# An encoder layer with PEER experts: routing of the gathered token blocks between the one-hot groups, part of their dot products beside the last up products, gathered v products from the first expert chunk

## The chip, the cores and the metric

One core of one Trainium2 chip. TensorE (PE; PEld is its weight load), VectorE (DVE), ScalarE (ACT), GpSimd (POOL) and SyncE (SP) each run their own instruction stream and wait for one another by semaphores; 16 DMA engines move the data. The metric is the device time of one execution in microseconds (us), the median of the runs.

## What is computed

One bidirectional encoder layer on 1024 tokens of width 1024, in float32. The change touches only the last sub-layer (PEER): 8 heads of product keys over 128 x 128 single-neuron experts. For each token and head the 16 best experts are picked from two lists of 16, their scores go through a softmax, and the output is a gated sum of expert rows:

```python
cand = s_top[..., 0, :, None] + s_top[..., 1, None, :]
best, sel = lax.top_k(cand, PEER_TOPK)
idx = jnp.take_along_axis(cand_idx, sel, axis=-1)
g = jax.nn.softmax(best, axis=-1)
def block(args):
    xb, ib, gb = args
    u = exp_u[ib]
    a = jax.nn.gelu(jnp.einsum('td,ted->te', xb, u)) * gb
    return jnp.einsum('te,ted->td', a, exp_v[ib])
```

Each token uses 128 of the 16384 experts (8 heads x 16).

## The kernel before

The 1024 tokens are eight blocks of 128. The first four (`ND`) are **dense**: all 16384 experts are computed for these 512 tokens as matrix products, 128 experts (a **chunk**) at a time, and a dense matrix of weights, zero where an expert wasn't chosen, multiplies the result. The last four (`NG`) are **gathered**: for each of the 128 slots of a token an indirect DMA fetches the expert's u row and v row from memory.

`up_and_lists` (L1630) runs two things at a time. The up products: for each of 128 chunks (`C`), SP loads the weights into `u_raw` (L1708), ACT rounds them to a high part (`split`, L1858), POOL subtracts to get the low part (L1735), PE multiplies in 8 row tiles ("pieces") of three products each (`piece`, L379 to L381 by way of `product3`), ACT applies the GELU (`chunk`, L1866) and stores it (L1868). All buffers of this path are double: `chunk(j)` ends with `split(j + 2)`. The lists: for each dense block DVE picks the experts (`routing`, from L1750), PE transposes the picks (L1945), DVE makes tables of them (`tables`), and then come 16 groups (`GROUPS`) of 8 tokens. In a group ACT computes key distances (`apart`, L1886), DVE turns them and the weights into one-hot factors (L1837, L1838, L1841), PE multiplies them (L1963, L1964) and ACT empties the result into `stage` (L1904), which SP stores (L1712). A dense block has 16 chunks (`PER_BLOCK`): 6 of them (`AHEAD`) run while DVE routes, the other ten are cut into 5 pieces a group (`UNITS`), ahead of that group's one-hot products in PE's order. In ACT's order a group is: empty its two halves, make the distances of the group after next, then the GELU of a chunk that ended in it and the split of the chunk two later. The remaining 64 chunks (from `LATE`) are the late part, where DVE routes the four gathered blocks; their lists (`expert_at`, `expert_of`, `weight_of`) are ready before the stage ends.

`experts` (L1976) then runs over the 128 chunks of v. SP loads the chunk's dense weights (`g`), its GELU values (`h`) and its v rows; DVE multiplies `g` by `h` (L2154), ACT and DVE split both factors (L2089, L2091, L2162, L2166), PE multiplies two chunks to a pair, and DVE adds the products to `y` (L2143). Beside it the gathered blocks: POOL issues four u fetches a chunk (`fetch_u`, L2061) into a ring of four rows, DVE makes one dot product of each (`dot`, L2136), and after 32 chunks (`SEG`) the 128 dots of a block give its gates. From chunk 32 on POOL issues four v fetches a chunk too (`fetch_v`, L2071, a ring of two slots), and PE adds the gated v rows (`mix`, L2204) between its pair's tiles. As the gates of block b exist after chunk 32(b + 1), the v products of the last block come after the last chunk, with nothing beside them; then ACT copies the row out (`row_out`, L2095).

The order of each engine's work is written out by hand; an engine does it strictly in that order.

Of the kernel before, what the change touches and what calls it, by code (L numbers as in the profile page):

```python
# [26 lines left out]
P = 128  # L27
# [20 lines left out]
ND = 4  # L48
NG = TB - ND

# [4 lines left out]
class Layer:  # L55
# [24 lines left out]
    def build(self):  # L80
        nc = self.nc
        with self.ctx:
# [23 lines left out]
            with ExitStack() as acts:  # L106
# [15 lines left out]
                with ExitStack() as mixing:  # L122
# [12 lines left out]
                         for name, dt in (("expert_at", U32), ("expert_of", U32), ("weight_of", F32))]  # L135
                self.route(hi, lo, lists)
# [1493 lines left out]
    def up_and_lists(self, vals, idxs, h2_hi, h2_lo, expert_at, expert_of, weight_of):  # L1630
# [16 lines left out]
        PER_BLOCK = 16  # L1647
# [23 lines left out]
        hid = [ps[:, s] for s in range(2)]  # L1671

        u_hi = [h2_hi[:, 2 * s:2 * s + 2, HALF:T] for s in range(2)]
        u_lo = [h2_lo[:, 2 * s:2 * s + 2, HALF:T] for s in range(2)]
        with ExitStack() as c:
# [20 lines left out]
            gelu = self.sb(c, "sc_gelu_t", [P, 2, HALF])  # L1696
            with nc.Block() as block:
                @block.sync
                def _(sp):
# [28 lines left out]
                @block.gpsimd  # L1728
                def _(pool):
                    pool.iota(iota16[:], [[1, TOPK]], base=0, channel_multiplier=0, allow_small_or_imprecise_dtypes=True).then_inc(iotas, 1)  # L1730
                    pool.iota(key_of[:], [[1, KEYS]], base=0, channel_multiplier=0, allow_small_or_imprecise_dtypes=True).then_inc(iotas, 1)
                    for j in range(C):
                        s = j % 2
                        pool.wait_ge(u_hi_done, j + 1)
                        pool.tensor_tensor(u_lo[s], u_raw[:, s].rearrange("p (h n) -> p h n", h=2), u_hi[s].bitcast(F32), ALU.subtract).then_inc(u_split, 1)  # L1735

                @block.vector
                def _(dve):
# [11 lines left out]
                    def routing(b):  # L1750
# [3 lines left out]
                        all_so_far()  # L1754
                        do(dve.tensor_tensor(cand[:], val[:, :, 0].unsqueeze(3).to_broadcast(shape), val[:, :, 1].unsqueeze(2).to_broadcast(shape), ALU.add))
                        all_so_far()
                        cflat = [cand[:, h].rearrange("p a b -> p (a b)") for h in range(HEADS)]
                        for h in range(HEADS):
                            do(dve.max(best[:, h, 0:8], cflat[h]))
                        all_so_far()  # L1760
                        for h in range(HEADS):
                            do(dve.match_replace(cand2[:, h], best[:, h, 0:8], cflat[h], LOWEST))
                        for h in range(HEADS):
                            do(dve.max_index(pos[:, h, 0:8], best[:, h, 0:8], cflat[h]))
                        all_so_far()
                        for h in range(HEADS):
                            do(dve.max(best[:, h, 8:16], cand2[:, h]))
                        all_so_far()

                        if b:  # L1770

                            dve.wait_ge(turned, b)
                        weight = picks[:, 2].rearrange("p (h k) -> p h k", k=TOPK)
                        dve.tensor_tensor(weight, best[:], best[:, :, 0:1].to_broadcast([P, HEADS, TOPK]), ALU.subtract).then_inc(exp_in, 1)
                        for h in range(HEADS):
                            do(dve.max_index(pos[:, h, 8:16], best[:, h, 8:16], cand2[:, h]))
                        all_so_far()
                        pflat = pos[:].rearrange("p h k -> p (h k)")
                        do(dve.tensor_single_scalar(pos_i[:, 0], pflat, 4, ALU.logical_shift_right))
                        do(dve.tensor_single_scalar(pos_i[:, 1], pflat, 15, ALU.bitwise_and))  # L1780
                        all_so_far()
                        do(dve.tensor_copy(pos_h[:], pos_i[:]))
                        all_so_far()
# [8 lines left out]
                        for side in range(2):  # L1792
                            do(dve.tensor_tensor(eq, pos_h[:, side].unsqueeze(2).to_broadcast([P, SEL, TOPK]),
                                                 iota16[:].unsqueeze(1).to_broadcast([P, SEL, TOPK]), ALU.is_equal))
                            all_so_far()
# [3 lines left out]
                        dve.wait_ge(exp_out, b + 1)  # L1799
                        do(dve.tensor_reduce(norm[:, 0], weight, AXX, ALU.add))  # L1800
                        all_so_far()
                        do(dve.reciprocal(norm[:, 1], norm[:, 0]))
                        all_so_far()
                        to = weight if b < ND else weight_of[:, b - ND].rearrange("p (h k) -> p h k", k=TOPK)
                        made = dve.tensor_tensor(to, weight, norm[:, 1].unsqueeze(2).to_broadcast([P, HEADS, TOPK]), ALU.mult)
                        if b < ND:
                            made.then_inc(chosen, 1)
                            return
                        g = b - ND
                        do(made)  # L1810
                        dve.scalar_tensor_tensor(picks[:, 0], picks[:, 0], float(KEYS), picks[:, 1], ALU.mult, ALU.add).then_inc(chosen, 1)
                        dve.wait_ge(chosen, b + 1)
                        do(dve.tensor_copy(expert_at[:, g], picks[:, 0]))
                        dve.wait_ge(turned, b + 1)
                        dve.tensor_copy(expert_of[:, g], ps[:, 2 + g % 2, 0:P]).then_inc(listed, 1)

                    def tables(b):
                        dve.wait_ge(turned, b + 1)
# [9 lines left out]
                        for q in range(GROUPS):  # L1828
# [5 lines left out]
                            for i in range(GROUP):  # L1834
# [7 lines left out]
                                              0.0, None, ALU.is_equal).then_inc(onehots, 1)  # L1842

                        dve.wait_ge(onehots, (b + 1) * GROUPS)
                    dve.wait_ge(iotas, 2)
# [5 lines left out]
                    dve.wait_ge(listed, NG)  # L1851

                @block.scalar
                def _(act):
# [20 lines left out]
                    def exponentials(b):  # L1875
                        act.wait_ge(exp_in, b + 1)
# [11 lines left out]
                    for b in range(ND):  # L1888
# [3 lines left out]
                        exponentials(b)  # L1892
# [8 lines left out]
                        for q in range(GROUPS):  # L1901
# [10 lines left out]
                    for b in range(ND, TB):  # L1912
                        j = LATE + (b - ND) * 8
                        for i in range(4):
                            chunk(j + i)
                        exponentials(b)
                        for i in range(4, 8):
                            chunk(j + i)
                    for j in range(LATE + 8 * NG, C):
# [3 lines left out]
                def _(pe):  # L1923
# [12 lines left out]
                    for b in range(ND):  # L1936
# [3 lines left out]
                        pe.wait_ge(chosen, b + 1)  # L1940
# [25 lines left out]
                    for b in range(ND, TB):  # L1966
                        for i in range(8):
                            for k in range(KT):
                                piece(LATE + (b - ND) * 8 + i, k)
                        pe.wait_ge(chosen, b + 1)  # L1970
                        pe.transpose(ps[:, 2 + b % 2, 0:P], picks[:, 0], self.ident[:]).then_inc(turned, 1)
                    for j in range(LATE + 8 * NG, C):
# [3 lines left out]
    def experts(self, y, expert_at, expert_of, weight_of):  # L1976
# [8 lines left out]
        DOTS = P // SEG  # L1985
        LANES = 4
# [24 lines left out]
        with ExitStack() as c:  # L2011
# [10 lines left out]
            dots = self.sb(c, "ex_dots", [P, 2, P])  # L2022
# [7 lines left out]
            with nc.Block() as block:  # L2030
                @block.sync
                def _(sp):
                    for s in range(2):
                        sp.dma_start(rows[:, s], self.h2_scr[s]).then_inc(rows_loaded[s], 16)
                    for j in range(C):
                        s = j % 2
                        if j % SEG == 0 and 1 <= j // SEG and j // SEG + 1 < NG:

                            s2 = j // SEG + 1
                            sp.wait_ge(dotted, P * (s2 - 1))  # L2040
                            sp.dma_start(rows[:, s2 % 2], self.h2_scr[s2]).then_inc(rows_loaded[s2 % 2], 16)
# [10 lines left out]
                def _(pool):  # L2052
# [3 lines left out]
                    def fetch_u(n):  # L2056
                        r = n % U_RING
                        if n >= U_RING:

                            pool.wait_ge(dotted, n - U_RING + 1)  # L2060
# [12 lines left out]
                    for j in range(C):  # L2073
                        for i in range(DOTS):
                            fetch_u(j * DOTS + i)
                        if j >= SEG:
                            fetch_v(j - SEG)
                    for m in range(C - SEG, C):
                        fetch_v(m)

                @block.scalar
                def _(act):
# [19 lines left out]
                    def gates_curve(b):  # L2102
                        act.wait_ge(dotted, P * (b + 1))
# [11 lines left out]
                    for j in range(C):  # L2115
                        if j and j % SEG == 0:
                            gates_curve(j // SEG - 1)
# [175 lines left out]
```

## Time and profile before

| what | us |
|---|---|
| median of 3 runs | 5246.27 (5245.39 to 5250.2) |
| the profiled execution | 5240.31 |
| its span, first to last instruction | 5238.7 |
| up products and lists | about 2365 to 3322 of the span |
| expert products and gathers | about 3326 to 5190 of the span |

The mean granted TensorE clock of the span is 0.869 of 2.4 GHz. Over the whole span PE is busy for 75%, DVE 56%, ACT 29% and POOL 29%; these averages hide that each stage has its own limit, so the stage is read first, then in it what an engine waited for.

How to read the rows: a line of instructions names the kernel's line, the engine, the operation, what it writes and reads, and the shape; in square brackets stands how long the engine had been idle and what released it. A row of a stretch gives each engine's busy time in it (with its number of instructions), the granted TensorE clock (PEclk), the mean busy share of the 16 DMA engines, and their rate.

### The profile page before, as it was taken

The page shows a single profiled execution, that of the slowest core. Times are in us where ns is not written, and L with a number is a line of the kernel's source. Part 1 is how long each engine was busy: PE and PEld are TensorE (multiplying, and loading weights), DVE is VectorE, ACT ScalarE, POOL GpSimd, SP SyncE. Part 2 cuts the span into 40 slices and gives each one's busy share as a digit, 9 for nine tenths or more (in the row PEclk, how much of TensorE's full clock was granted, in tenths as well). Part 3 has the DMA queues.
Part 4 walks back from the last instruction along what each step waited for, and adds up shares of the span by engine and source line. Part 5 has one row for each costly group of instructions (what it writes and reads, how often), then busy time and mean ns, then how long its engine had stood idle before and what let it go on. Part 6 is the DMA issues. An engine that isn't in the chain of part 4 may idle for free. (4 is left out here: it accounts for less than half of the span.)

```text
span 5238.7 us, 51173 instructions
## 1 busy us (share of the span) xinstructions
PE 3932.2 (75%) x17580; PEld 2817.8 (54%) x17580; DVE 2948.3 (56%) x5772; ACT 1494.8 (29%) x2141; POOL 1543.4 (29%) x1206
## 2 busy tenths in 40 slices
PE   2899997798858875987788899677666666666643
PEld 1666664677746754875666688555334334333300
DVE  5566675013343313777777680599666666666602
ACT  3444443333322123115656533111111111111100
POOL 0000000000010000002222244444767667777653
PEclk9899997899978986998889999888888888888876
DMA  3000000778833254102444444699999999999986
GB/s 123 19 27 22 18 20 7 238 251 286 297 134 110 77 206 155 49 24 97 151 147 155 152 147 146 248 337 339 387 381 381 377 378 379 388 387 382 343 309 241
DMA packets 381115, 1088.57 MB, mean 208 GB/s; under 512 B 35712, under 2 KB 101632, under 8 KB 377728
## 3 DMA queue, kind: packets, MB, share of 16 engines
q0 software_dynamic: 153216, 566.30, 28.6%
q1 hardware_dynamic: 184512, 400.40, 22.3%
q10 hardware_dynamic: 43200, 119.56, 6.0%
q8 instruction: 96, 1.57, 0.1%
q14 instruction: 91, 0.75, 0.0%
HBM read 920.44 MB, written 165.68 MB: 207 GB/s over the span
## 5 line engine op out<-in xcount | busy, mean ns | idle before, releaser
L379 PE MATMUL psum<-act_hi,v_hi 128*128 128x512 f32 x1024 | 491.4, 480 | 533.1 <-DVE v_lo L2166 418.9
L2136 DVE CUSTOM_DVE_ANT_0 ex_u_rows<-ex_u_rows,ex_rows 128x1024 f32<-128x1024 f32 x512 | 622.5, 1216 | 400.6 <-DMA ex_u_rows<-u_rows_scratch,expert_at 400.5
L2071 POOL DMA_INDIRECT ex_v_rows<-peer_v_dram,expert_of x512 | 602.0, 1176 | 352.3 <-PE psum L2204 213.9
L2061 POOL DMA_INDIRECT ex_u_rows<-u_rows_scratch,expert_at x512 | 586.4, 1145 | 323.7 <-DVE ex_dots L2136 197.1
L379 PEld LDWEIGHTS psum<-act_hi,v_hi 128*128 128x128 f32 x1024 | 223.4, 218 | 795.8 <-issue 581.5
L379 PE MATMUL psum<-in_hi 128*128 128x512 f32 x1024 | 428.1, 418 | 119.5 <-POOL in_lo L1735 119.0
L1735 POOL TENSOR_TENSOR in_lo<-sc_u_raw,in_hi 128x1024 fp32r<-128x1024 f32 x128 | 312.2, 2439 | 637.9 <-ACT in_hi L1858 637.9
L2089 ACT ACTIVATE act_hi<-g 128x512 fp32r<-128x512 f32 x128 | 80.8, 631 | 1382.7 <-DVE g L2154 1354.3
L380 PE MATMUL psum<-act_lo,v_hi 128*128 128x512 f32 x1024 | 451.3, 441 | 0.0
L381 PE MATMUL psum<-act_hi,v_lo 128*128 128x512 f32 x1024 | 447.8, 437 | 0.0
L1033 POOL DMA_DIRECT2D gates_ada<-w_adaT_dram x16 | 8.7, 542 | 1429.7 <-PEq L518 934.3
L380 PE MATMUL psum<-in_lo,in_hi 128*128 128x512 f32 x1024 | 413.8, 404 | 0.0
L381 PE MATMUL psum<-in_hi,in_lo 128*128 128x512 f32 x1024 | 413.7, 404 | 0.0
L2204 PE MATMUL psum<-ex_v_rows,ex_spread 128*32 128x512 f32 x2048 | 300.8, 676 | 124.4 <-DMA ex_v_rows<-peer_v_dram,expert_of 124.4
L2143 DVE TENSOR_TENSOR y<-y,psum 128x512 f32<-128x512 f32 x512 | 346.8, 678 | 7.1 <-PE psum L381 7.1
L379 PEld LDWEIGHTS psum<-in_hi 128*128 128x128 f32 x1024 | 202.5, 198 | 176.4 <-POOL in_lo L1735 137.1
L1837 DVE TENSOR_SCALAR sc_w_hi<-sc_key_of,sc_key_pair,sc_weight_parts 128x128 f16<-128x128 f16 x512 | 198.4, 387 | 118.0 <-PE psum L1964 117.7
L381 PEld LDWEIGHTS psum<-act_hi,v_lo 128*128 128x128 f32 x1024 | 223.1, 218 | 55.9
L380 PEld LDWEIGHTS psum<-act_lo,v_hi 128*128 128x128 f32 x1024 | 225.9, 221 | 39.1
L379 PE MATMUL psum<-in_hi,front_w_hi_t 128*128 128x512 f32 x512 | 215.0, 420 | 15.4 <-DVE front_w_lo_t L476 15.4
L381 PEld LDWEIGHTS psum<-in_hi,in_lo 128*128 128x128 f32 x1024 | 201.4, 197 | 45.0
L380 PEld LDWEIGHTS psum<-in_lo,in_hi 128*128 128x128 f32 x1024 | 202.7, 198 | 39.3
(339 smaller groups left out, 8127.3 us busy)
## 6 DMA issues: line engine op xcount, KB each, us to landing
sc_u_raw<-peer_uT_dram SPq DMA_DIRECT2D x128, 512.0 KB, 3.3
v_raw<-peer_v_dram SPq DMA_DIRECT2D x128, 512.0 KB
front_r_in<-peer_uT_dram SPq DMA_DIRECT2D x96, 512.0 KB, 4.5
u_rows_scratch<-front_r_out ACTq DMA_DIRECT2D x96, 512.0 KB, 3.8
hidden_scratch<-sc_gelu_t ACTq DMA_DIRECT2D x128, 256.0 KB, 2.5
route_scratch<-sc_stage SPq DMA_DIRECT2D x32, 1024.0 KB
g<-route_scratch SPq DMA_DIRECT2D x128, 256.0 KB
h<-hidden_scratch SPq DMA_DIRECT2D x128, 256.0 KB
```

The source lines that it names most:

```text
L379: pe.matmul(out, w_hi, x_hi, start=start, stop=False)
L380: pe.matmul(out, w_hi, x_lo, start=False, stop=False)
L381: return pe.matmul(out, w_lo, x_hi, start=False, stop=stop)
L1033: pool.dma_start(ada[:, s], a["w_adaT"][:, bass.ds(at[s], 2), :]).then_inc(ada_loaded[s], 16)
L1735: pool.tensor_tensor(u_lo[s], u_raw[:, s].rearrange("p (h n) -> p h n", h=2), u_hi[s].bitcast(F32), ALU.subtract).then_inc(u_split, 1)
L1837: dve.tensor_scalar(w_hi[:, s, i], key_of[:], at_first, parts[:, 0, t:t + 1], ALU.is_equal, ALU.mult)
L2061: pool.indirect_dma_start(u_rows[:, r], None, every_u, bass.IndirectOffsetOnAxis(ap=expert_at[:, n // P, n % P:n % P + 1], axis=0)).then_i ...
L2071: pool.indirect_dma_start(v_rows[:, r * LANES + lane], None, every_v, bass.IndirectOffsetOnAxis(ap=expert_of[:, m // 32, t:t + 1], axis=0) ...
L2089: act.activation(act_hi[:, ring], g[:, s], ACT.Copy).then_inc(a_hi_done, 1)
L2136: dve.tensor_tensor_reduce(out=u_rows[:, r], in0=u_rows[:, r], in1=rows[:, b % 2], scale=1.0, scalar=0.0, op0=ALU.mult, op1=ALU.add, accum ...
L2143: dve.tensor_tensor(to, to, ps[:, n % 4], ALU.add).then_inc(added, 1)
L2204: last = pe.matmul(ps[lane * 32:(lane + 1) * 32, 4 + half], spread[:, first:first + 32], v_rows[:, r * LANES + lane, half * HALF:(half + 1 ...
```

## The change

- `up_and_lists`: `PER_BLOCK` goes from 16 to 20, so a dense block carries 20 chunks, 6 ahead and 14 in its groups (`UNITS` 7), and the late part has 48 chunks. `routing` is cut into parts: a dense block's parts 0 to 9 run in one go as before; those of the gathered block with the same number run one after each group of `tables`, with the exponential on ACT in group 4 and the transpose on PE after group 11.
- 144 u fetches (`EARLY_DOTS`) and their dots move from `experts` into the late part, three a chunk; POOL issues them ahead of that chunk's low part. The ring of four rows and the token rows lie in the buffers of the routing and the one-hots (`cand`, `cand2`, `away`, `second`); `dots` lives over both stages.
- `experts`: the first block's gates exist at the start, so `fetch_v` and `mix` run from chunk 0 with chunk j's own index; the other 368 u fetches and dots run in the first 92 chunks. The v products after the last chunk go. Half of `y` is no longer zeroed, and the other half only after the first gates.

```diff
-        PER_BLOCK = 16
+        PER_BLOCK = 20
+        TAIL = C - LATE
+        PER_CHUNK = EARLY_DOTS // TAIL
+        EXP_AT, CHOSEN_AT, TURN_AT, LIST_AT = 4, 9, 11, 14
...
+                        if b == ND:
+                            for g in range(2):
+                                sp.dma_start(rows[g], self.h2_scr[g]).then_inc(rows_loaded[g], 16)
...
                     for j in range(C):
                         s = j % 2
+                        if j >= LATE:
+                            if j == LATE:
+                                pool.wait_ge(listed, NG)
+                            for i in range(PER_CHUNK):
+                                fetch_u((j - LATE) * PER_CHUNK + i)
                         pool.wait_ge(u_hi_done, j + 1)
...
                             dve.tensor_scalar(second[:, s].rearrange("k g n -> k (g n)"), away[:, s].rearrange("k g n -> k (g n)"),
                                               0.0, None, ALU.is_equal).then_inc(onehots, 1)
+                            routing(2 * b + 1, q)
...
                     for b in range(ND):
-                        routing(b)
+                        for part in range(CHOSEN_AT + 1):
+                            routing(2 * b, part)
                         tables(b)
-                    for b in range(ND, TB):
-                        routing(b)
                     dve.wait_ge(listed, NG)
+                    for n in range(EARLY_DOTS):
+                        dot(n)
...
+                            if q == EXP_AT:
+                                exponentials(2 * b + 1)
                             if UNITS * (q + 1) >= KT * (made + 1 - AHEAD):
                                 chunk(j + made)
                                 made += 1
...
+                            if q == TURN_AT:
+                                pe.wait_ge(chosen, 2 * b + 2)
+                                if b >= 2:
+                                    pe.wait_ge(listed, b - 1)
+                                pe.transpose(ps[:, 2 + b % 2, 0:P], picks[:, 0], self.ident[:]).then_inc(turned, 1)
...
# experts
+        DOT_CHUNKS = (NG * P - EARLY_DOTS) // DOTS
...
                     for j in range(C):
-                        for i in range(DOTS):
-                            fetch_u(j * DOTS + i)
-                        if j >= SEG:
-                            fetch_v(j - SEG)
-                    for m in range(C - SEG, C):
-                        fetch_v(m)
+                        if j < DOT_CHUNKS:
+                            for i in range(DOTS):
+                                fetch_u(EARLY_DOTS + j * DOTS + i)
+                        fetch_v(j)
...
-                        if j and j % SEG == 0:
-                            gates(j // SEG - 1)
+                        if j % SEG == 0:
+                            gates(j // SEG)
+                        if j == 0:
+                            dve.memset(y[:, :, 0:HALF], 0.0).then_inc(zeroed, 1)
...
                     for pair in range(C // 2):
-                        m = 2 * pair - SEG
-                        if m >= 0 and m % 32 == 0:
-                            turn_gates(m // 32)
-                            if m:
-                                turn_row(m // 32 - 1)
+                        m = 2 * pair
+                        if m % SEG == 0:
+                            turn_gates(m // SEG)
...
-                    turn_gates(NG - 1)
-                    turn_row(NG - 2)
-                    for m in range(C - SEG, C):
-                        mix(m, 0)
-                        mix(m, 1)
                     turn_row(NG - 1)
```

## Rows read from the trace of the kernel before

**Rows 1.** Busy time by stretch, us (instructions); one-hot block, late chunks twice, experts twice

```profile
core 0: us, PE busy (x) PEld busy (x) DVE busy (x) ACT busy (x) POOL busy (x), PEclk, DMA share, GB/s
2521.00:2669.00 148.00, 117.95 (x644) 93.15 (x643) 111.97 (x358) 94.35 (x195) 38.65 (x16) 0.90 0.44 143
...
2970.00:3148.00 178.00, 176.57 (x774) 143.99 (x773) 137.56 (x304) 64.59 (x76) 81.04 (x32) 1.00 0.58 190
3148.00:3322.00 174.00, 173.52 (x766) 143.39 (x764) 0.00 (x0) 51.84 (x63) 74.30 (x31) 1.00 0.40 138
3340.00:3640.00 300.00, 213.62 (x744) 159.32 (x744) 292.54 (x472) 49.95 (x64) 137.67 (x131) 0.85 0.92 330
...
4100.00:4540.00 440.00, 296.87 (x1289) 170.43 (x1289) 302.27 (x484) 53.01 (x68) 305.55 (x254) 0.84 0.99 381
```

**Rows 2.** Timeline of one turn in a one-hot block: start, duration, instruction [idle before]

```profile
2583.78 1.99 ACT L1904 ACTIVATE sc_stage<-psum 128x512 f32<-128x512 f32 x2 [4.63 <-PE psum L1964]
...
2588.85 1.06 ACT L1858 ACTIVATE in_hi<-sc_u_raw 128x1024 fp32r<-128x1024 f32 x1 [0.40 <-ACT sc_gelu_t L1866]
...
2589.98 2.34 POOL L1735 TENSOR_TENSOR in_lo<-sc_u_raw,in_hi 128x1024 fp32r<-128x1024 f32 x1 [12.41 <-ACT in_hi L1858]
...
2592.37 0.79 PE L379 MATMUL psum<-in_hi 128*128 128x512 f32 x1 [5.39 <-POOL in_lo L1735]
...
2594.94 1.03 ACT L1904 ACTIVATE sc_stage<-psum 128x512 f32<-128x512 f32 x1 [5.03 <-PE psum L1964]
```

**Rows 3.** Timeline of ACT, same block: groups 1, 9, 11 and 15 emptied

```profile
2568.99 2.01 ACT L1904 ACTIVATE sc_stage<-psum 128x512 f32<-128x512 f32 x2 [0.20 <-PE psum L1964]
...
2626.30 1.07 ACT L1904 ACTIVATE sc_stage<-psum 128x512 f32<-128x512 f32 x1 [0.18 <-PE psum L1964]
...
2639.82 1.07 ACT L1904 ACTIVATE sc_stage<-psum 128x512 f32<-128x512 f32 x1 [3.38 <-PE psum L1964]
...
2666.80 1.06 ACT L1904 ACTIVATE sc_stage<-psum 128x512 f32<-128x512 f32 x1 [0.48 <-PE psum L1964]
```

**Rows 4.** Groups by line, 2970 to 3322: busy us, mean ns, idle before

```profile
L1735 POOL TENSOR_TENSOR in_lo<-sc_u_raw,in_hi 128x1024 fp32r<-128x1024 f32 x63 | 155.3, 2466 | 190.8 <-ACT in_hi L1858 190.8
...
L1877 ACT ACT_TABLE_LOAD x4 | 5.1, 1283 | 0.1
L1866 ACT ACT_TABLE_LOAD x4 | 5.1, 1283 | 0.1
L1774 DVE TENSOR_TENSOR sc_picks<-sc_best 128x128 f32<-128x128 f32 x4 | 3.7, 927 | 0.1
...
L1877 ACT ACTIVATE sc_picks<-sc_picks 128x128 f32<-128x128 f32 x4 | 1.2, 311 | 0.0
```

**Rows 5.** Groups by line of DVE in the one-hot blocks, 2365 to 2970

```profile
L1774 DVE TENSOR_TENSOR sc_picks<-sc_best 128x128 f32<-128x128 f32 x4 | 1.2, 292 | 0.1
```

**Rows 6.** Timeline of ACT: GELU of chunk 63 and of chunk 127

```profile
2968.92 0.63 ACT L1866 ACTIVATE sc_gelu_t<-psum 128x512 f32<-128x512 f32 x1
...
3321.56 0.60 ACT L1866 ACTIVATE sc_gelu_t<-psum 128x512 f32<-128x512 f32 x1 [4.84 <-PE psum L381]
```

**Rows 7.** Timeline, experts: DVE begins chunks 0, 31 and 127; the last row copied

```profile
3338.43 0.63 DVE L2154 SCALAR_TENSOR_TENSOR g<-g,h 128x512 f32<-128x512 f32 x1
...
3625.65 0.68 DVE L2154 SCALAR_TENSOR_TENSOR g<-g,h 128x512 f32<-128x512 f32 x1
...
4942.94 0.68 DVE L2154 SCALAR_TENSOR_TENSOR g<-g,h 128x512 f32<-128x512 f32 x1
...
5187.65 1.02 ACT L2095 ACTIVATE ex_row<-psum 128x1024 f32<-128x1024 f32 x1 [214.12 <-PE psum L2204]
```

**Rows 8.** Groups by line in the experts' full-DMA stretch, 4100 to 4540

```profile
L2136 DVE CUSTOM_DVE_ANT_0 ex_u_rows<-ex_u_rows,ex_rows 128x1024 f32<-128x1024 f32 x129 | 156.9, 1216 | 143.1 <-DMA ex_u_rows<-u_rows_scratch,expert_at 143.1
L2061 POOL DMA_INDIRECT ex_u_rows<-u_rows_scratch,expert_at x128 | 146.8, 1147 | 49.4 <-issue 37.2 <-DVE ex_dots L2136 12.2
...
L2204 PE MATMUL psum<-ex_v_rows,ex_spread 128*32 128x512 f32 x512 | 70.1, 620 | 0.0
```

More of the change, by code:

```diff
@@ L49 @@
 NG = TB - ND
+EARLY_DOTS = 144
 Q0, K0, V0, ZU0, ZV0, GA0, GG0 = 0, 8, 16, 24, 32, 40, 48
@@ L135, in build @@
                          for name, dt in (("expert_at", U32), ("expert_of", U32), ("weight_of", F32))]
+                lists.append(far.enter_context(nc.sbuf_tensor("dots", [P, 2, P], F32, side="right")))
                 self.route(hi, lo, lists)
@@ L1671, in up_and_lists @@
         hid = [ps[:, s] for s in range(2)]
+        U_RING = 4
+        TAIL = C - LATE
+        PER_CHUNK = EARLY_DOTS // TAIL
+        EXP_AT, CHOSEN_AT, TURN_AT, LIST_AT = 4, 9, 11, 14
+        rows_loaded = [self.sem(f"sc_rows_loaded{s}") for s in range(2)]
+        u_got = [self.sem(f"sc_u_got{r}") for r in range(U_RING)]
+        dotted = self.sem("sc_dotted")
         u_hi = [h2_hi[:, 2 * s:2 * s + 2, HALF:T] for s in range(2)]
@@ L1696, in up_and_lists @@
             gelu = self.sb(c, "sc_gelu_t", [P, 2, HALF])
+            rows = [w[:].rearrange("k s g n -> k (s g n)").bitcast(F32) for w in (away, second)]
+            flat_cand = (cand[:].rearrange("p h a b -> p (h a b)"), cand2[:].rearrange("p h c -> p (h c)"))
+            u_rows = [flat_cand[r // 2][:, r % 2 * D:(r % 2 + 1) * D] for r in range(U_RING)]
             with nc.Block() as block:
@@ L1748, in all_so_far, with routing @@
                             dve.wait_ge(chain, n[0])
-                    def routing(b):
+                    def routing(n, part):
+                        b = n // 2 if n % 2 == 0 else ND + n // 2
+                        g = b - ND
                         shape = [P, HEADS, TOPK, TOPK]
@@ L1806, in routing @@
[L1806 to L1814, printed above, removed]
@@ L1911, in _ @@
                         assert made == PER_BLOCK
[L1912 to L1919, printed above, removed]
+                    for j in range(LATE, C):
                         chunk(j)
@@ L1965, in _, with experts @@
                                 last.then_inc(matrices, 1)
[L1966 to L1972, printed above, removed]
+                            if q == TURN_AT:
[3 more added lines that the diff above has]
+                                pe.transpose(ps[:, 2 + b % 2, 0:P], picks[:, 0], self.ident[:]).then_inc(turned, 1)
+                    for j in range(LATE, C):
                         for k in range(KT):
                             piece(j, k)
-    def experts(self, y, expert_at, expert_of, weight_of):
+    def experts(self, y, expert_at, expert_of, weight_of, dots):
         nc, a, ps = self.nc, self.a, self.psum
@@ L2032, in _ @@
                 def _(sp):
-                    for s in range(2):
-                        sp.dma_start(rows[:, s], self.h2_scr[s]).then_inc(rows_loaded[s], 16)
+                    for g2 in range(1, 3):
+                        sp.dma_start(rows[:, g2 % 2], self.h2_scr[g2]).then_inc(rows_loaded[g2 % 2], 16)
                     for j in range(C):
                         s = j % 2
[L2037 to L2041, printed above, removed]
+                        if j == SEG:
+                            sp.wait_ge(dotted, 2 * P - EARLY_DOTS)
+                            sp.dma_start(rows[:, 1], self.h2_scr[3]).then_inc(rows_loaded[1], 16)
                         if j >= 2:
@@ L2155, in _ @@
                         tiles = range(4 * (j % 2), 4 * (j % 2) + 4)
+                        next_dots = range(EARLY_DOTS + j * DOTS, EARLY_DOTS + (j + 1) * DOTS) if j < DOT_CHUNKS else range(0)
                         if j == 2:
-                            dve.wait_ge(zeroed, 1)
+                            dve.wait_ge(zeroed, 2)
                         if j >= 2:
                             add(j // 2 - 1, tiles[0:1])
-                        dot(j * DOTS)
+                        for n in next_dots[0:1]:
+                            dot(n)
                         dve.wait_ge(a_hi_done, j + 1)
```

161 lines of the change are left out of this document (99 added, 62 removed).

## The prediction

> **What bounds the kernel now.** I read the table by stage first, because the change touches only two stages: the up products with the routing lists (2365 to 3322 us) and the expert products with the gathers (3326 to 5190 us). [rows 1] show three different limits. In a one-hot block (2521 to 2669) no engine is full: PE is busy 118 of 148 us, DVE 112, the DMA share is 0.44. In the late chunks (2970 to 3322) PE is full at granted clock 1.00, and DVE routes the gathered blocks beside it for nothing, 137.6 us for four, or 34.4 us each. In the expert stage the first quarter is DVE's (292.5 of 300 us), and from 3640 on the DMA engines are full: share 0.99 at 381 GB/s.
>
> Next I read the timeline to see what holds a one-hot block. [rows 2] follow one turn: ACT starts to empty a group's matrices at 2583.78, makes the next distances, runs the GELU of the chunk that ended in this group, and only then splits the chunk two later (2588.85); POOL makes its low part at 2589.98, and PE, idle for 5.39 us, starts on it at 2592.37. From emptying to the first product that needs it is 8.59 us, always in this order. PE must then finish that chunk's pieces in the next group before it can do that group's one-hot products, which ACT empties at 2594.94. So a group whose pieces reach into a chunk not yet split costs 8.59 us and those pieces, whatever the engines' busy shares say.
>
> **Part 1: chunks and routing in the blocks.** A block goes from 16 chunks to 20, with the six ahead unchanged, so a group carries 7 pieces (up products of one of a chunk's 8 row tiles) where it had 5, and 14 of 16 groups end a chunk where 10 did. Counting pieces, 7 to a group and 8 to a chunk, groups 2 to 6 reach 5, 4, 3, 2 and 1 pieces into the unsplit chunk, and groups 10 to 14 do the same again. The spacing with 1 piece is 11.16 us [rows 2]; with 4 it is 14.79 us from 2568.99 to 2583.78 and 13.52 us from 2626.30 to 2639.82, mean 14.15 [rows 2, 3]. One piece more is thus 1.0 us (PE runs at the 1.2 GHz level right after such a stall: its first products of [rows 2] take 0.79 us). Five such groups cost 15.1 + 14.15 + 13.2 + 12.2 + 11.2 = 65.8 us. Of the other five spacings between group 1 and group 15, two are ACT's own round (2583.78 to the end of the split at 2589.91, 6.1 us), one is a chain of 8.59 us that began a group earlier and a whole group (7.7), one is PE's own 7 pieces and one-hots (5.7), the last is 6.1 again: together 25.6. The gathered block's exponential now stands in ACT's chain in group 4: two table loads of 1.28 us and 0.31 us [rows 4], 2.9. Sum 2 x 65.8 + 25.6 + 2.9 = 160 us, where the kernel before takes 97.8 (2568.99 to 2666.80) [rows 3]: +62 us a block. The first routing part delays the second group's one-hots by about 3.4 us (34.4 over ten parts), of which I take 3. That is +65 a block and +260 for four. The 16 chunks leave the late part, at 5.51 us each (2968.92 to 3321.56 over 64) [rows 6]: -88. **Net +172 us.** If PE kept 2.4 GHz through the stalls, a piece would be 0.68 us and the five groups 55.5, which takes 82 us off; at 1.2 GHz throughout it is some 10 more.
>
> DVE itself does not set the pace there: (112 - 34.4)/16 = 4.8 us a group of its own work [rows 1] and 3.4 of routing is 8.3, under every long spacing, and it may run a group ahead. The added transposes fall into PE's stalls, and no queue but DVE, ACT and PE is passed.
>
> **Part 2: 144 fetches and dots beside the last 48 chunks**, 3 to a chunk. No row shows a chunk with them, so I bound its period. From below: by the DMA engines, 0.40 x 5.51 = 2.2 us of today's traffic [rows 1, 6] and three fetches of 512 KB at 381 GB/s, 1.38 us each, is 6.3. By POOL: a fetch takes (146.8 + 37.2)/128 = 1.44 us beside working DVE [rows 8] and the low part 2.47 [rows 4], so 6.8 of it, and the low part that PE waits for is queued behind the fetches, which in turn wait for dots, since the ring holds four rows. I take 7.2, nearest to POOL's sum with its waits, and keep 6.3 to 8.3. That is 48 x (7.2 - 5.51) = +81. The last block's 8 MB of stage is stored in the first eight of these chunks: the share of 0.58 against 0.40 over 178 us [rows 1] is 32 us of DMA time, 4 a chunk, and 6.3 + 4 is 3.1 above 7.2, so +25 (0 if the queue spreads it). The first dots wait for the token rows, which SP can load only after the last group: +5. **Net +111 us.** PE's idle gaps of 1.7 us a chunk are new; today's late chunks have none.
>
> What the row shows of the port: the 128x128 subtraction at L1774 takes 0.29 us in the blocks [rows 5] and 0.93 us in the late part, where POOL's low parts run against it [rows 4]. The Trainium skill (SBUF — State Buffer, section "Who interferes with whom") says that a DVE instruction with two SBUF inputs and a GpSimd one that reads SBUF shut each other out for a whole instruction; a dot has two such inputs, so this rule speaks against dots beside low parts, and by it a low part could wait for a whole dot. The trace agrees in kind; what it would do to this sum stands among the rivals.
>
> **Part 3: the expert stage.** Two changes pull against each other. The products with gathered v rows start with the first chunk, so the tail with gathers alone (4942.94 to 5187.65 [rows 7], 244.7 us of which some 27 remain for the last pair) goes, 218 us. But chunks of the first quarter then carry eight fetches and run at the full-DMA period of 13.72 us (3625.65 to 4942.94 over 96) instead of 9.27 (3338.43 to 3625.65 over 31) [rows 7]: 32 x 4.45 = 142 back. By itself that step is worth only some 75 us, as the bytes are the same. The 144 early fetches then leave 368 for the first 92 chunks, and the last 36 have four fetches and 1 MB: 3.15 MB at 381 GB/s is 8.3 us; DVE would need 302.3/32.1 - 4 x 1.22 = 4.5 us [rows 1, 8], PE 5.51 for its 24 products and 2.2 for the 16 small ones (70.1 over 32) [rows 8]. I take 8.8, as the DMA share does not reach 1 where nothing else waits for it; between 8.3 and 9.8. Sum: 92 x 13.72 + 35 x 8.8 + 27 = 1597 against 1849 before (3338.43 to 5187.65), and 3 less for half of y's memset. **Net -255 us** (-275 to -218). The gates that now stand ahead of the first chunk are two small instructions under the first loads.
>
> **The sum** is 172 + 111 - 255 = **+28 us**. The profiled execution took 5240.31 us with its span of 5238.7, and the median of the runs is 5246.27, 6 above; so 5268 on the profile's scale and **5274 us** on the median's. A difference of 0.2% (10.5 us) is about what a measurement of this kernel can tell.
>
> **Rivals.**
> (a) Faster: the late chunks take the fetches nearly for nothing. One mechanism: POOL issues three fetches in the 3 us that it idles today and the DMA engines (share 0.40) have the room, so the period is the DMA sum of 6.3 and the stage's store spreads. Then part 2 is +43 and the sum -40: 5206 us. For it: POOL's 74.3 of 174 us busy [rows 1]; against: its low part ends only just in time for PE even now. It decides at a period of 6.9 without the store's 25 us and at 6.4 with it.
> (b) Slower still: low parts and dots shut each other out, and the low part waits for a dot in nearly every chunk: POOL's sum 6.8 + 1.2 (a dot of [rows 8]) = 8.0. That is 48 x 0.8 = 38 more: 5312 us. By the page named above this is what happens; the row of L1774 shows the exclusion but with short instructions.
> (c) No change: part 2 near +80, or PE at 2.4 GHz for part of the stalls, and the three parts cancel: about 5246 us. In this case the change moves work from the gathers' tail into an ACT chain and gains nothing.
>
> **Chances.** Forecast 0.43, (a) 0.29, (b) 0.13, (c) 0.15. So faster 0.29, the same 0.15, slower 0.56. With so near a balance of three large terms the range has to take in both signs: 5190 (part 2 at its floor and part of the full-clock gain) to 5345 (case (b) and the expert stage at 9.8 us). The forecast's own range is 5258 to 5300.
>
> **What would show it.** After: four blocks of some 215 us each (ends of chunks 20, 40, 60, 80), with POOL's low part as the releaser of PE's stalls in groups 2 to 6 and 10 to 14; 48 late chunks of 7.2 us, the first eight near 10, PE's clock below 1.00 there; experts with period 13.7 to chunk 92, then 8.8, and no tail. Wrong if a block stays near 175 us, if the late chunks stay under 6.5 us, or if the expert stage's first 92 chunks run under 13.3 us.

## The result, and the profile after

The changed kernel takes 5283.8 us (median of 8 runs, 5277.1 to 5296.6), the kernel before 5250.8 beside it: a ratio of 1.0056 with a 95% interval of 1.0039 to 1.0073. It is slower by 33 us, and the prediction was 5274. The profiled execution has a span of 5278.8 us, 40.1 more than before. Where those 40 us come from, by stage:

| stage | before, us | after, us | difference | forecast |
|---|---|---|---|---|
| one-hot blocks, and the 16 chunks that left the late part | 605 + 16 x 5.51 | 883 | +190 | +172 |
| the last 48 chunks | 48 x 5.51 | 359.9 | +95 | +111 |
| gap to the first expert chunk, and the expert products | 16.3 + 1849.2 | 12.2 + 1608.1 | -245 | -255 |

The busy time by stretch, which answers to [rows 1] (length of the stretch, then PE, PEld, DVE, ACT and POOL, each in us with its instructions, then granted TensorE clock, DMA share, GB/s): a one-hot block, the late chunks, the experts with dots, the experts without.

```profile
2596.00:2815.00 219.00, 152.26 (x742) 118.98 (x740) 133.69 (x437) 104.58 (x207) 51.21 (x21) 0.83 0.34 112
...
3330.00:3607.00 277.00, 225.86 (x930) 174.54 (x928) 161.09 (x230) 62.02 (x76) 238.68 (x151) 0.98 0.91 321
...
4100.00:4540.00 440.00, 297.08 (x1289) 171.62 (x1289) 301.81 (x481) 53.37 (x69) 316.33 (x257) 0.84 1.00 382
...
4870.00:5200.00 330.00, 284.63 (x1389) 168.26 (x1389) 183.93 (x257) 57.76 (x74) 151.14 (x139) 0.96 0.92 335
```

In the block no engine is full, as before, but now PE (the first of the five engines) is idle for 67 of 219 us, and the granted clock is 0.83 instead of 0.90. In the late chunks POOL (the last of the five) is busy for 86% of the time, and PE for 82% where it was 99%.

The turn of a one-hot block, which answers to [rows 2]; start, duration, instruction, idle time before it and its releaser:

```profile
2643.85 1.96 ACT L1961 ACTIVATE sc_stage<-psum 128x512 f32<-128x512 f32 x2 [3.29 <-PE psum L2016]
...
2648.89 1.06 ACT L1915 ACTIVATE in_hi<-sc_u_raw 128x1024 fp32r<-128x1024 f32 x1 [0.40 <-ACT sc_gelu_t L1923]
...
2650.03 2.35 POOL L1765 TENSOR_TENSOR in_lo<-sc_u_raw,in_hi 128x1024 fp32r<-128x1024 f32 x1 [18.37 <-ACT in_hi L1915]
...
2652.42 0.79 PE L381 MATMUL psum<-in_hi 128*128 128x512 f32 x1 [5.17 <-POOL in_lo L1765]
...
2658.87 2.01 ACT L1961 ACTIVATE sc_stage<-psum 128x512 f32<-128x512 f32 x2 [8.93 <-PE psum L2016]
```

From emptying to PE's first product it is 8.57 us again, and the group then has five pieces to go: a spacing of 15.0 us from group 1 to group 2. In the third block the spacings from group 1 to group 15 are 15.0, 13.7, 15.0, 15.5, 11.9, 6.0, 8.1, 5.8, 15.5, 14.0, 13.1, 12.4, 12.0 and 6.8 us, 164.8 together (forecast 160), with PE waiting for POOL's low part wherever the group reaches into an unsplit chunk.

The late part and the experts, which answer to [rows 6, 7]: GELU of chunk 79 and of chunk 127; DVE beginning expert chunks 0, 92 and 127; the last row copied.

```profile
3246.97 0.64 ACT L1923 ACTIVATE sc_gelu_t<-psum 128x512 f32<-128x512 f32 x1
...
3606.90 0.60 ACT L1923 ACTIVATE sc_gelu_t<-psum 128x512 f32<-128x512 f32 x1 [6.47 <-PE psum L383]
...
3619.69 0.63 DVE L2203 SCALAR_TENSOR_TENSOR g<-g,h 128x512 f32<-128x512 f32 x1
...
4880.31 0.68 DVE L2203 SCALAR_TENSOR_TENSOR g<-g,h 128x512 f32<-128x512 f32 x1
...
5203.68 0.68 DVE L2203 SCALAR_TENSOR_TENSOR g<-g,h 128x512 f32<-128x512 f32 x1
...
5227.78 1.02 ACT L2144 ACTIVATE ex_row<-psum 128x1024 f32<-128x1024 f32 x1 [21.74 <-PE psum L2258]
```

92 expert chunks with dots take 13.70 us each and the 35 behind them 9.24, and nothing but 24 us follows the last one. What a late chunk is made of is seen in POOL's timeline, one chunk long:

```profile
3405.45 1.76 POOL L1755 DMA_INDIRECT sc_cand<-u_rows_scratch,expert_at  x1 [0.16 <-issue]
3407.51 1.27 POOL L1755 DMA_INDIRECT sc_cand<-u_rows_scratch,expert_at  x1 [0.30 <-issue]
3409.09 0.94 POOL L1755 DMA_INDIRECT sc_cand<-u_rows_scratch,expert_at  x1 [0.30 <-issue]
3410.05 2.38 POOL L1765 TENSOR_TENSOR in_lo<-sc_u_raw,in_hi 128x1024 fp32r<-128x1024 f32 x1
```

POOL is hardly idle: three fetches, two of them longer than the 0.94 us of the third, and the low part, 7.1 us in all with the short gaps between. The groups by line of the same stretch (busy us, mean ns, idle before) show who pays:

```profile
L1755 POOL DMA_INDIRECT sc_cand<-u_rows_scratch,expert_at x113 | 149.5, 1323 | 32.0 <-issue 27.8 <-DVE dots L1898 4.2
L1898 DVE CUSTOM_DVE_ANT_0 sc_cand<-sc_cand,sc_away 128x1024 f32<-128x1024 f32 x99 | 139.1, 1418 | 99.1 <-DMA sc_cand<-u_rows_scratch,expert_at 98.3
L381 PE MATMUL psum<-in_hi 128*128 128x512 f32 x310 | 127.0, 410 | 51.0 <-POOL in_lo L1765 51.0
...
L1765 POOL TENSOR_TENSOR in_lo<-sc_u_raw,in_hi 128x1024 fp32r<-128x1024 f32 x38 | 90.3, 2375 | 0.7
```

PE waits 51 us for the low part, the low part waits for nothing, and fetches wait for dots for only 4.2 us in 277. Over the last 32 chunks (ends of the GELUs of chunks 95 and 127) the period is 7.23 us.

### The profile page after: what moved, and what is told of

It reads as the page before. It is cut to its first block and busy times, and to the rows that moved or that the text cites. A ratio compares the mean times of both kernels' runs of the same rounds, so it can differ in the third digit from the quotient of the medians.

```text
span 5278.8 us, 51193 instructions
## 1 busy us (share of the span) xinstructions
PE 3943.8 (75%) x17580; PEld 2823.3 (53%) x17580; DVE 2939.7 (56%) x5772; ACT 1495.1 (28%) x2141; POOL 1620.2 (31%) x1206
## 3 DMA queue, kind: packets, MB, share of 16 engines
q8 instruction: 96, 1.57, 0.1%
## 5 line engine op out<-in xcount | busy, mean ns | idle before, releaser
L2122 POOL DMA_INDIRECT ex_v_rows<-peer_v_dram,expert_of x512 | 636.5, 1243 | 418.8 <-PE psum L2258 281.7
L381 PE MATMUL psum<-in_hi 128*128 128x512 f32 x1024 | 454.8, 444 | 336.4 <-POOL in_lo L1765 336.4
L2183 DVE CUSTOM_DVE_ANT_0 ex_u_rows<-ex_u_rows,ex_rows 128x1024 f32<-128x1024 f32 x368 | 447.0, 1216 | 397.8 <-DMA ex_u_rows<-u_rows_scratch,expert_at 397.8
L2112 POOL DMA_INDIRECT ex_u_rows<-u_rows_scratch,expert_at x368 | 434.7, 1181 | 125.7 <-issue 111.3
L382 PE MATMUL psum<-act_lo,v_hi 128*128 128x512 f32 x1024 | 439.2, 429 | 0.0
L382 PE MATMUL psum<-in_lo,in_hi 128*128 128x512 f32 x1024 | 432.0, 422 | 0.0
L383 PE MATMUL psum<-in_hi,in_lo 128*128 128x512 f32 x1024 | 430.2, 420 | 0.0
L1883 DVE TENSOR_SCALAR sc_w_hi<-sc_key_of,sc_key_pair,sc_weight_parts 128x128 f16<-128x128 f16 x512 | 164.0, 320 | 271.0 <-PE psum L2016 270.9
L2258 PE MATMUL psum<-ex_v_rows,ex_spread 128*32 128x512 f32 x2048 | 276.2, 611 | 39.5 <-DMA ex_v_rows<-peer_v_dram,expert_of 39.5
L1898 DVE CUSTOM_DVE_ANT_0 sc_cand<-sc_cand,sc_away 128x1024 f32<-128x1024 f32 x128 | 182.9, 1446 | 152.3 <-DMA sc_cand<-u_rows_scratch,expert_at 130.3
```

Of the source, the lines that this page charges most:

```text
L381: pe.matmul(out, w_hi, x_hi, start=start, stop=False)
L382: pe.matmul(out, w_hi, x_lo, start=False, stop=False)
L383: return pe.matmul(out, w_lo, x_hi, start=False, stop=stop)
L1883: dve.tensor_scalar(w_hi[:, s, i], key_of[:], at_first, parts[:, 0, t:t + 1], ALU.is_equal, ALU.mult)
L1898: dve.tensor_tensor_reduce(out=u_rows[r], in0=u_rows[r], in1=rows[g], scale=1.0, scalar=0.0, op0=ALU.mult, op1=ALU.add, accum_out=dots[:, ...
L2112: pool.indirect_dma_start(u_rows[:, r], None, every_u, bass.IndirectOffsetOnAxis(ap=expert_at[:, n // P, n % P:n % P + 1], axis=0)).then_i ...
```

## The experiments

The theory is the prediction's: ACT's chain sets the blocks, POOL's sum the late chunks, the bytes the experts. The rivals for the blocks are the routing that DVE now does between the groups, and for the late chunks the DMA engines, the order of POOL's queue, and the ring of four rows. Each ratio is to runs of the kernel before that were made beside that run (5255 to 5261 us).

**GELU and split ahead of the emptying, changed kernel.**

```diff
                         for q in range(GROUPS):
+                            if UNITS * (q + 1) >= KT * (made + 1 - AHEAD):
+                                chunk(j + made)
+                                made += 1
                             for quad in (2 * q, 2 * q + 1):
...
-                            if UNITS * (q + 1) >= KT * (made + 1 - AHEAD):
-                                chunk(j + made)
-                                made += 1
```

> The changed kernel with one thing moved: in a one-hot group ACT does the GELU of the chunk that ended in it, and the split of the chunk two later, ahead of emptying the group's matrices and of the next distances, not behind them. Theory (ACT's chain of 8.6 us sets the spacing of the groups): the chain shrinks to some 4.5 us counted from the chunk's end, which PE's other chunk covers; what is late next is DVE in groups 0 to 9 (4.8 us of one-hots and 3.4 of routing, 8.3) and ACT's round of about 6.3 in the rest. A block goes from 218 us to about 172, four give -184: 5100 us. Rival (the routing that DVE does between the groups makes the blocks long): spacings of 12 to 15 us stay, blocks above 200 us, 5230 us or more.

It takes 5037.5 us, 0.958 of the kernel before (0.955 to 0.961): 246 us less than the changed kernel, where 184 were expected. The blocks fall from 218 to 155 us, and the fourth ends 253 us earlier; the late part and the experts give 8 back. ACT's timeline in the second block:

```profile
2599.74 0.58 ACT L1923 ACTIVATE sc_gelu_t<-psum 128x512 f32<-128x512 f32 x1
...
2600.72 1.06 ACT L1915 ACTIVATE in_hi<-sc_u_raw 128x1024 fp32r<-128x1024 f32 x1 [0.40 <-ACT sc_gelu_t L1923]
...
2602.62 2.03 ACT L1964 ACTIVATE sc_stage<-psum 128x512 f32<-128x512 f32 x2 [0.84 <-PE psum L2016]
...
2609.47 2.05 ACT L1964 ACTIVATE sc_stage<-psum 128x512 f32<-128x512 f32 x2 [0.69 <-PE psum L2016]
```

The split now starts before the emptying, and the spacing is 6.9 us. In the middle of that block, from 2577 to 2623, the longest waits of PE are for another engine (us, times, longest):

```profile
PE psum L2015 <- DVE sc_second L1887: 9.5, 5, 3.5
...
PE psum L381 <- POOL in_lo L1765: 0.2, 1, 0.2
```

From 2505 to 2623, DVE (the third engine of the row) is busy for 111.7 of 118.1 us:

```profile
2505.20:2623.30 118.10, 103.76 (x558) 83.00 (x556) 111.71 (x339) 77.59 (x148) 38.90 (x16) 0.96 0.54 176
```

So the chain was the bound, and DVE with its routing is what is late next, as expected; most of the spacings of groups 2 to 9 (6.1 to 9.2 us) are cheaper than the 8.3 I gave all of the first ten. The move also changes PE's clock, as the stalls go: in the third block PE's idle time falls from 66.7 to 20.1 us, and its busy time for the same products from 151.8 to 135.0 us, at a granted clock of 0.94 instead of 0.83. So about a quarter of the gain comes by way of the clock, which no run varied alone.

**The same move in the kernel before**, the same diff with 16 chunks a block.

> The kernel before with the same move on ACT, and 16 chunks a block as before. Theory: the groups from 1 to 15 take 97.8 us with the chain and some 15 x 5.5 = 80 without it; with four blocks some -75 us: 5175 us. Rival (PE's clock or DVE holds the groups there): within 10 us of 5250.

5158.0 us, a ratio of 0.981 (0.978 to 0.983), -97 us where -75 was expected: a block falls from 150 to 125 us. The chain was in the kernel before too.

**20 chunks a block and nothing else, kernel before.**

```diff
-        PER_BLOCK = 16
+        PER_BLOCK = 20
```

> The kernel before with 20 chunks in a block, 7 pieces to a group, and nothing else: the gathered blocks are still routed beside the late chunks, of which 48 are left. Theory: the chain alone lengthens a block by some 60 us (no routing part, no exponential in it), four make 240, less 88 for the 16 late chunks: +150, 5400 us. Rival (the routing in the groups is what costs): a block grows only by the four chunks' 22 us and the total stays at 5250 us.

5413.5 us, a ratio of 1.029 (1.026 to 1.033). The last three blocks take 211.6 us each with no routing in their groups, 62.0 more than before (149.6); the changed kernel's take 218.3. Groups 1 and 15 of the second block are emptied at

```profile
2643.18 1.07 ACT L1904 ACTIVATE sc_stage<-psum 128x512 f32<-128x512 f32 x1 [2.91 <-PE psum L1964]
...
2801.69 1.09 ACT L1904 ACTIVATE sc_stage<-psum 128x512 f32<-128x512 f32 x1 [2.99 <-PE psum L1964]
```

158.5 us apart, against 97.8 in [rows 3]. So the four chunks cost 62 us a block, and the routing, the exponential and the transpose that the change puts there another 6.6.

**Fetches without dots, changed kernel.** Two of the edited places:

```diff
                         if n >= U_RING:
-                            pool.wait_ge(dotted, n - U_RING + 1)
+                            pool.wait_ge(u_got[r], 16 * (n // U_RING))
...
-                    for n in range(EARLY_DOTS):
-                        dot(n)
+                    dve.memset(dots[:], 0.0).then_inc(dotted, 1)
```

> The changed kernel with the 144 early dots left out and their fetches kept; a fetch waits for the landing of the one four before it, and the gates of the first two gathered blocks are thus wrong. Theory (the late chunk is POOL's sum, and the fetches and the low part are stretched by dots on DVE): fetches fall from 1.3 us to 0.94 and 0.3 between them, 3 x 1.24 + 2.4 = 6.1, with the DMA sum at 6.3: a period of 6.3 to 6.5 instead of 7.2, -40 us, 5240 us. Rival (DMA or the fetches' own cost sets the period): it stays at 7.0 to 7.2.

5245.3 us (one run; 5283.8 with the dots). The period of the last 32 chunks is 6.19 us, and POOL's timeline shows three short fetches:

```profile
3454.21 0.95 POOL L1754 DMA_INDIRECT sc_cand<-u_rows_scratch,expert_at  x1 [0.16 <-issue]
3455.47 0.94 POOL L1754 DMA_INDIRECT sc_cand<-u_rows_scratch,expert_at  x1 [0.31 <-issue]
3456.71 0.93 POOL L1754 DMA_INDIRECT sc_cand<-u_rows_scratch,expert_at  x1 [0.30 <-issue]
3457.66 2.40 POOL L1764 TENSOR_TENSOR in_lo<-sc_u_raw,in_hi 128x1024 fp32r<-128x1024 f32 x1
```

Dots on DVE lengthen a fetch on POOL from 0.94 to 1.32 us on average, which with three to a chunk is 1.1 us of the 7.23. The DMA engines are no bound at 7.23 us: without the dots their share rises from 0.91 to 1.00.

**No early fetches or dots, changed kernel.**

```diff
-                            for i in range(PER_CHUNK):
-                                fetch_u((j - LATE) * PER_CHUNK + i)
```

> The changed kernel with the 144 early fetches and dots left out of the late chunks (the expert stage still makes only its 368, so the gates of the first two gathered blocks are wrong). Theory: the late chunks return to the up products' own 5.5 us, 48 of them take 264 us where the changed kernel takes 360: -96, 5187 us; the blocks stay at 218 us. Rival (the late chunks are longer for another reason, as the stage's stores or the buffers that now stand elsewhere): above 6 us a chunk, 5215 us or more.

5193.4 us (one run), and 5.44 us a chunk over the last 32, the same as in the kernel before. The late part takes 268.7 us instead of 359.9: of the 95 us that part 2 costs, 91 go with the fetches and dots, and the stores and the buffers by themselves are worth some 4.

**240 early dots, changed kernel.**

```diff
-EARLY_DOTS = 144
+EARLY_DOTS = 240
```

> The changed kernel with 240 early dots, five to a late chunk, and 272 in the first 68 expert chunks. Theory (late chunks are POOL's sum): five fetches of 1.3 us with 0.3 between and a low part of 2.4 are 10.4 us a chunk, 48 x 3.2 = +154; in the expert stage 24 chunks go from 13.7 us to 9.3, -106: +48, 5330 us. Rival (DMA sets the late chunks: 2.2 + 5 x 1.38 = 9.1): +91 - 106, 5270 us.

5411.8 us, 82 more than expected. The experts gained their part (1608 to 1508 us, -100 for -106), but the late chunks take 592 us, 11.9 us each at the end, not 10.4. Waits from 3330 to 3640 (us, times, longest):

```profile
PE psum L381 <- POOL in_lo L1765: 113.8, 26, 7.2
...
POOL sc_cand L1755 <- DVE dots L1898: 62.4, 41, 3.8
```

With five fetches a chunk and a ring of four, a fetch must wait for a dot of its own burst: 62.4 us over 26 low parts is 2.4 us a chunk, which POOL's sum left out.

**The low part ahead of the fetches, changed kernel**: in POOL's loop the two lines of the low part stand ahead of the three fetches.

> The changed kernel with POOL's low part ahead of a late chunk's three fetches, not behind them. Theory (the period is POOL's whole sum of 7.1 us, in whatever order): no change, 5284 us within 10. Rival (PE waits because the low part is queued behind the fetches): the period falls to the DMA sum of 6.3, -40 us, 5240 us.

5287.4 us (one run), and 7.25 us a chunk. The order of POOL's queue decides nothing when the queue is full.

**Low parts on DVE, with GELU and split ahead.** In the late part POOL has only the fetches.

```diff
...
+                    low(LATE)
+                    for j in range(LATE, C):
+                        if j + 1 < C:
+                            low(j + 1)
+                        for i in range(PER_CHUNK):
+                            dot((j - LATE) * PER_CHUNK + i)
...
```

> The changed kernel with the GELU and split moved ahead (as in the first run) and the late chunks' low parts on DVE, one chunk ahead of its dots. Theory (POOL's sum of 7.2 is the late bound, and DVE has 7.2 - 3 x 1.3 free): POOL then has only three fetches, 4 to 5 us, and the DMA sum of 6.3 is next: 48 x 0.9 = -43 against the first run, 4995 us. Rival (dots that wait for their rows hold the low part back on DVE): 5037 us or more.

5017.6 us, a ratio of 0.956 (0.953 to 0.958): 20 us less than the first run, not 43, half of it in the late part (352.9 us instead of 362.8; 7.09 us a chunk at the end). Taking POOL's sum away showed the next bound, in the waits from 3100 to 3320:

```profile
POOL sc_cand L1755 <- DVE dots L1899: 74.2, 49, 4.5
DVE sc_cand L1899 <- DMA sc_cand<-u_rows_scratch,expert_at: 70.8, 44, 5.1
```

Fetches wait for dots and dots for fetches: the ring of four goes round with nothing to spare. My rival was another wait (PE for DVE), which is there too, but smaller.

**A ring of six on top of that.**

```diff
-        U_RING = 4
+        U_RING = 6
...
+            u_rows += [t[:].rearrange("k s g n -> k (s g n)").bitcast(F32) for t in (w_hi, w_lo)]
```

> The run with GELU and split moved ahead and the late low parts on DVE, with a ring of six rows for the early fetches instead of four (the two further rows lie in the one-hot factors' buffers). Theory (once POOL has no low part, the fetches wait for dots, 74 us of 220 in that run, so the ring's turn sets the 7.1 us a chunk): the period falls to the DMA sum of 6.3 to 6.5, 48 x 0.7 = -34, 4984 us. Rival (the DMA engines are already what bounds these chunks, at a share of 0.94): no change, 5018 us within 10.

4974.6 us, a ratio of 0.946 (0.944 to 0.948), the fastest of all. The late chunk falls to 5.71 us, under the DMA sum of 6.3; the busy time from 3100 to 3300 shows what is full now:

```profile
3100.00:3300.00 200.00, 199.40 (x840) 154.78 (x840) 167.47 (x248) 57.09 (x69) 164.94 (x104) 1.00 1.03 412
```

PE is busy for 199.4 of 200 us at granted clock 1.00, almost as in the kernel before (5.44 us a chunk there), with 144 fetches and dots beside it. The DMA engines are full too (share 1.03, 412 GB/s); which of the two sets the 5.71 was not told apart. A ring of six with the low parts left on POOL was not run.

## Why the prediction was right, point by point

**What bounds a block** (right). The chain, 8.59 us before and 8.57 after, stands in ten of the 14 spacings; the prediction's sum of 160 us for them all became 164.8. The 20-chunk run tells the chunks' share (62 us) from the routing's, and the two series of five long spacings in its third block take 65.7 and 65.4 us where 65.8 was forecast. The moved GELU shows that the order on ACT is the cause and not DVE: the same work then takes 155 us. The low clock hangs on the same order, for it rises when the stalls go. Two slips of the working did no harm. The 14.79 and 13.52 us, read as one spacing, each span two (groups 1 to 3 and 9 to 11); the group between is emptied while PE waits for the same split. And there are four other spacings, not five: 25.6 us adds four, and they took 26.7.

**+65 us a block** (a little low: 68.7 in the last three, 69.5 in the mean of four). The chunks cost 62.0 us where 59 was given, routing and exponential 6.6 where 5.9 was. The exponential is as forecast: group 5's spacing is 3.0 us longer than in the 20-chunk run. The 3 us of the routing were put in the wrong place, and that they nearly sum up right is luck. From the start of the block to group 1 it is only 0.5 us longer than in the 20-chunk run; the largest delay of the routing is in group 4, whose spacing in the third block is 15.0 us (13.2 forecast, 13.0 in the 20-chunk run). There POOL's low part starts under a routing product on DVE and takes 3.56 us, not 2.34:

```profile
2896.38 2.29 DVE L1799 TENSOR_TENSOR sc_cand<-sc_pos_h,sc_iota 128x2048 f16<-128x2048 f16 x1
...
2897.30 3.56 POOL L1765 TENSOR_TENSOR in_lo<-sc_u_raw,in_hi 128x1024 fp32r<-128x1024 f32 x1 [11.34 <-ACT in_hi L1915]
```

The low part ends 2.19 us after that product, about its own length. The same low part takes 3.56 or 3.57 us in all four blocks. The other 0.6 us is PE's: from its first product to the emptying it takes 5.1 us at granted clock 0.50, in the 20-chunk run 4.5 us at 0.61. The prediction looked for such exclusion only between dots and low parts.

**DVE does not set the pace** (right). With the chain in place PE waits 61.0 us for low parts in the third block and 5.7 for DVE; when the chain goes, PE's next wait is for DVE.

**The late chunk of 7.2 us** (right in size, 7.23, and in that POOL's full queue sets it). The allowance of 0.4 us above POOL's sum of 6.8 was meant for waits in the ring, and those are 0.1 us a chunk; what fills it is the fetch, 1.57 us with its issue where 1.44 was given. The terms beside it were too large: the stage's stores and the first dots were given +30 us, and the late part took 13 us more than 48 chunks of 7.23, so the whole part came to 95 instead of 111. The DMA floor of 6.3 us is no floor: the ring of six runs under it. Rival (a) falls with the period: it needed less than 6.9 us.

**Rival (b), dots and low parts shut each other out** (they do, but the low part doesn't pay). The rule of the Trainium skill (SBUF — State Buffer, section "Who interferes with whom") is that a DVE instruction with two SBUF inputs and a GpSimd instruction that reads SBUF lock each other out, and that the order of issue decides which of them waits. The trace agrees, as in this turn of the late part:

```profile
3402.92 2.37 POOL L1765 TENSOR_TENSOR in_lo<-sc_u_raw,in_hi 128x1024 fp32r<-128x1024 f32 x1
...
3404.55 1.84 DVE L1898 CUSTOM_DVE_ANT_0 sc_cand<-sc_cand,sc_away 128x1024 f32<-128x1024 f32 x1 [2.47 <-DMA sc_cand<-u_rows_scratch,expert_at]
```

The dot ends some 1.1 us after the low part. So do all 36 dots that start at least 0.1 us before the end of a low part, 1.08 to 1.09 us behind it whenever they started; the mean dot is thus 1.42 us, and 1.22 where the low parts are on DVE or in the experts [rows 8]. The low part keeps its 2.375 us: it starts as a fetch ends, when seldom a dot is under way (2 of 48). The price falls on the fetch, the next thing on POOL. The one at 3405.45, shown above, starts under that dot and ends 0.82 us after it. Of the 81 fetches that start with more than 0.2 us of a dot to go, 79 end 0.81 to 0.83 us behind the dot, and the other 63 of the 144 take 0.93 to 0.99 us. So each low part holds up a dot, and dots hold up fetches, on the engine that has no time to spare.

**The experts, -255** (measured -245). 92 chunks at 13.70 us (13.72 given) and 35 at 9.24 (8.8 given, 9.8 its upper bound). In that last stretch PE is busy 284.6 of 330 us, and POOL waits for PE to free a slot of v rows:

```profile
POOL ex_v_rows L2122 <- PE psum L2258: 141.3, 33, 10.3
```

so the DMA share of 0.92 may come from the ring of two slots or from PE; the two weren't told apart. That gathered v products from chunk 0 by themselves are worth only some 75 us follows from the periods of both kernels (9.27 and 13.70 us), and was not run alone.

**The sum.** +28 forecast, +40 in the profiled executions, +33 in the medians: slower, within the forecast's own range of 5258 to 5300. It is a small difference of three large terms, which were off by +18, -16 and +10 us. The first two cancel, and that is luck: with like signs such errors add up to 44 us, more than the difference that was forecast.

## What to carry to other kernels

Before work is put into a stretch where no engine is full, follow one turn of its chain and count whose order stands between two steps: here moving three lines in ACT's order was worth 97 us to the kernel before and 246 us to the changed one, while the change itself, which filled the stretch, lost what it gained. When a bound is taken away, name the next and measure it: POOL's sum, the ring of four and PE lay within 2 us of one another, so only taking the first two away gave the 63 us. Two engines that no semaphore ties together took turns here, DVE and POOL: when an instruction takes longer than usual, look at what ran on the other engines as it started. Work moved beside other work is free only while each queue it passes, POOL's too, has the time.

## What the runs showed of the hardware

- An indirect fetch of 128 rows occupies POOL for 0.94 us when DVE is idle, and for 1.32 us in the mean when DVE makes 128x1024 float32 dots beside it. One that starts under a dot ends 0.81 to 0.83 us after the dot (79 of 81). In the expert stage of the changed kernel, from 3700 to 4600 us, it is the same under DVE's subtractions, which also read two inputs from SBUF (0.81 us after them, 22 of 23). The 18 fetches that start under the additions to `y`, which read one input from PSUM, keep their 0.94 us. What it is in DVE that a fetch waits for no run shows.
- A dot that starts under POOL's low part ends 1.08 to 1.09 us after it (36 of 36), and a low part that started under a 2.29 us routing product took 3.56 us instead of 2.34.
- The DMA engines moved 381 to 385 GB/s in the experts with every share at 0.99 to 1.00, but 412 GB/s in the late chunks of the last run (share 1.03), where a store stands beside the loads and fetches. A rate read in one stage was no ceiling for another.
